# Decayed keys and both mixer outputs transposed by SyncE's transfers instead of TensorE

**Trace summary.** The page is one execution under the profiler, slowest core; times in us unless marked ns, Lnnn a source line. Parts: engine busy times, 40 slices in busy tenths (PEclk is TensorE's granted clock), DMA queues, the critical chain, the costliest instruction groups (busy, mean ns, idle before and its releaser), DMA issues.

```text
span 2464.3 us, 41255 instructions; the slowest of 8 cores (2459.7 to 2464.3 us)
## 1 busy us (share of the span) xinstructions
PE 2412.5 (98%) x13010; PEld 1165.2 (47%) x13256; DVE 1246.9 (51%) x2049; ACT 775.3 (31%) x1828; POOL 441.4 (18%) x629
## 2 busy tenths in 40 slices
PE   7999999999999899999999999999999999999998
PEld 4544444444444444444444444444445445444553
DVE  1141423233234655756756756756657557566524
ACT  2111111111114235335335245145155154154110
POOL 2001011111010312313213212212113123123000
PEclk9999999999999999999999999999999999999999
DMA  9989856373767984596763654844745745745531
GB/s 155 171 187 240 160 111 150 78 148 83 144 97 245 253 238 147 170 265 186 204 208 128 200 188 132 230 156 149 220 146 167 217 138 176 214 144 156 179 112 60
DMA packets 231137, 415.86 MB, mean 169 GB/s; under 512 B 119552, under 2 KB 140288, under 8 KB 229632
## 3 DMA queue, kind: packets, MB, share of 16 engines
q1 hardware_dynamic: 216432, 362.73, 48.7%
q0 software_dynamic: 14496, 50.47, 14.4%
HBM read 351.01 MB, written 114.56 MB: 189 GB/s over the span
## 4 chain that ended last, share of the span: by engine, by line
PE 96%; DMA 1%; issue 1%; DVE 1%; SPq 0%; POOL 0%; ACT 0%; another core or an unknown queue 0%; POOLq 0%; DVEq 0%; ACTq 0%
PE ps L500 48%; PE ps L528 25%; PE ps L549 7%; PE ps L586 5%; PE ps L670 5%; PE ps L506 2%; PE ps L603 1%; PE ps L614 1%; PE ps L560 1%; DMA R<-w13a 1%; DMA R<-st_in 0%; DMA R<-win_b 0%; PE ps L655 0%; PE ps L658 0%; PE ps L646 0%
## 5 line engine op out<-in xcount | busy, mean ns | idle before, releaser
L500 PE MATMUL ps<-XT,R 128*128 128x512 bf16 x5474 | 1238.4, 379 | 12.1 <-DMA R<-w13a 2.0
L500 PEld LDWEIGHTS ps<-XT,R 128*128 128x128 bf16 x5632 | 544.3, 98 | 644.6 <-issue 12.0
L528 PE MATMUL ps<-W,HT 128*128 128x512 bf16 x2754 | 608.4, 379 | 3.3
L1091 DVE TENSOR_TENSOR HT<-SIL,ps 128x512 bf16<-128x512 f32 x352 | 242.1, 688 | 462.4 <-PE ps L500 283.6
L528 PEld LDWEIGHTS ps<-W,HT 128*128 128x128 bf16 x2816 | 275.1, 98 | 330.0
L1088 DVE SCALAR_TENSOR_TENSOR SIL<-SIL,ps 128x512 f32<-128x512 f32 x198 | 135.8, 686 | 355.3 <-PE ps L500 281.6
L825 ACT ACTIVATE SIL<-ps 128x512 f32<-128x512 f32 x154 | 91.9, 597 | 438.5 <-PE ps L500 438.5
L1103 DVE SCALAR_TENSOR_TENSOR XR<-ps,XR 128x512 f32<-128x512 f32 x198 | 132.4, 687 | 188.9 <-PE ps L528 126.4
L823 ACT ACTIVATE SIL<-ps 128x512 f32<-128x512 f32 x198 | 119.7, 604 | 282.4 <-PE ps L500 277.1
L549 PE MATMUL ps<-XM,R 128*128 128x512 bf16 x814 | 186.5, 379 | 0.9
L844 ACT CAST XB<-XR 128x1024 bf16<-128x1024 f32 x66 | 68.7, 1041 | 374.5 <-DVE XR L1117 366.1
(11 more groups left out here) (189 smaller groups left out, 1735.9 us busy)
## 6 DMA issues: line engine op xcount, KB each, us to landing
R<-w13b_b SPq DMA_DIRECT2D x176, 512.0 KB, 3.8
R<-win_b SPq DMA_DIRECT2D x99, 512.0 KB, 5.0
x_d<-XR SPq DMA_DIRECT2D x66, 512.0 KB, 3.8
XR<-x_d SPq DMA_DIRECT2D x66, 512.0 KB, 5.0
R<-w13a_b SPq DMA_DIRECT2D x41, 512.0 KB, 4.8
R<-wout_b SPq DMA_DIRECT2D x36, 512.0 KB, 5.8
XR<-xin SPq DMA_DIRECT2D x33, 512.0 KB, 5.0
y<-XR SPq DMA_DIRECT2D x33, 512.0 KB, 4.0
```

Of the source, the lines that this page charges most:

```text
L500: x = e.matmul(ps[pr + i][:], lhsT=R4[:, sl, kc, i * 128:(i + 1) * 128], rhs=XT[:, kc, :], start=(kc == 0), stop=(kc == 7))
L528: x = e.matmul(ps[b][:], lhsT=hTs[u > 0][:, j, :] if m == S else HT[:, j, m * 128:(m + 1) * 128], rhs=W2[:, j * 1024 + h * 512:j * 1024 + ...
L1091: e.tensor_tensor(out=HT[:, j, :], in0=SIL[j % 2][:], in1=ps[pr + 1][:], op=ALU.mult).then_inc(v_f.h, v_f.t((u, j)))
```

**Timings so far.**

| | us |
|---|---|
| timed, median of 3 | 2953.91 |
| timed, each | 2666.63, 2956.65, 2953.91 |
| profiled execution | 2465.89 |
| its span, slowest core | 2464.3 |
| spans of the 8 cores | 2459.7 to 2464.3 |
| TensorE matmul busy | 2412.5 (98%) |
| VectorE / ScalarE / GpSimd busy | 1246.9 / 775.3 / 441.4 |

**Reference program.**

```python
# one decoder layer; D_MODEL 1024, D_FF 2816, 8 attention heads of 64, 2 kv heads,
# window 128, 4 HGRN2 heads of 128 x 128
x = LN1(ALPHA * x + 0.5 * swiglu(x, ffn1_w13, ffn1_w2))
x = LN2(ALPHA * x + mixer(x))
x = LN3(ALPHA * x + 0.5 * swiglu(x, ffn2_w13, ffn2_w2))

def mixer(h):
    qa, ka, va, hq, hf, hi, hg = split(h @ w_in)
    oa = rms_norm(sliding_window_attention(qa, ka, va, sinks), attn_norm_g)
    f = lb + (1 - lb) * sigmoid(hf)
    oh, S = hgrn2(silu(hq), 1 - f, hi, log(f), S0)     # per chunk:
    #   S = exp(b_last) * S + (k * exp(b_last - b))^T @ v      (the decayed keys)
    oh = rms_norm(oh, hgrn_norm_g) * silu(hg)
    return concat([oa, oh]) @ w_out, S
```

**Change tried.** The decayed keys (KPS) go to KTOK, and the attention output (OAN) and HGRN2 output (OHN) to XM, by `dma_start_transpose` on SyncE from SBUF to SBUF; TensorE's transposes and ScalarE's copies for them are gone (the sample tile's keys stay as they were). KTOK and OHN get two buffers each. The output projections of blocks 0, 2 and 3 move from slots 15, 21, 23 to 16, 22, 24, with the steps behind them; a part of the row loads, the loads of the next tile's XM and its first weights move one slot later.

```diff
--- before.py
+++ after.py
@@ -84,25 +84,26 @@
     p[5] = [("q", t, 2), ("q", t, 3), ("kq", t)]
     p[6] = [("sc", t, 0, 0), ("hg", t, 0), ("hg", t, 1), ("qq", t), ("kp", t, 0), ("kp", t, 1)]
     p[7] = [("sc", t, 0, 1), ("hg", t, 2), ("hi", t, 0), ("kp", t, 2), ("kp", t, 3)]
-    p[8] = [("pv", t, 0, 0), ("hi", t, 1), ("hi", t, 2)]
-    p[9] = [("pv", t, 0, 1), ("sc", t, 1, 0), ("as", t, 0), ("hi", t, 3)]
+    p[8] = [("pv", t, 0, 0), ("hi", t, 1), ("hi", t, 2), ("kt", t, 0)]
+    p[9] = [("pv", t, 0, 1), ("sc", t, 1, 0), ("as", t, 0), ("hi", t, 3), ("kt", t, 1)]
     p[10] = [("ka", t, 0), ("sc", t, 1, 1), ("ub", t, 0)]
-    p[11] = [("ou", t, 0), ("pv", t, 1, 0), ("ub", t, 1), ("sr", t, 0), ("ga", t, 0)]
+    p[11] = [("ou", t, 0), ("pv", t, 1, 0), ("ub", t, 1), ("sr", t, 0), ("ga", t, 0), ("kt", t, 2)]
     p[12] = [("pv", t, 1, 1), ("sc", t, 2, 0), ("as", t, 1), ("hg", t, 3)]
     p[13] = [("ka", t, 1), ("sc", t, 2, 1), ("on", t, 0)]
-    p[14] = [("ou", t, 1), ("pv", t, 2, 0), ("ub", t, 2), ("tr", t, 0), ("sr", t, 1), ("ga", t, 1)]
-    p[15] = [("pv", t, 2, 1), ("w", t, 0), ("as", t, 2), ("on", t, 1), ("R2", t, 0)]
-    p[16] = [("sc", t, 3, 0), ("tr", t, 1)]
+    p[14] = [("ou", t, 1), ("pv", t, 2, 0), ("ub", t, 2), ("tr", t, 0), ("sr", t, 1), ("ga", t, 1), ("kt", t, 3)]
+    p[15] = [("pv", t, 2, 1), ("as", t, 2), ("on", t, 1)]
+    p[16] = [("sc", t, 3, 0), ("w", t, 0), ("R2", t, 0), ("tr", t, 1)]
     p[17] = [("ka", t, 2), ("sc", t, 3, 1), ("N2", t, 0)]
     p[18] = [("ou", t, 2), ("ub", t, 3), ("w", t, 1), ("sr", t, 2), ("ga", t, 2), ("S2", t, 0), ("C2", t, 0), ("R2", t, 1)]
     p[19] = [("pv", t, 3, 0), ("ka", t, 3), ("on", t, 2), ("N2", t, 1)]
     p[20] = [("pv", t, 3, 1), ("ou", t, 3), ("tr", t, 2), ("as", t, 3), ("sr", t, 3), ("ga", t, 3), ("S2", t, 1), ("C2", t, 1)]
-    p[21] = [("w", t, 2), ("on", t, 3), ("R2", t, 2)]
-    p[22] = [("X2", t, 0), ("tr", t, 3), ("N2", t, 2)]
-    p[23] = [("w", t, 3), ("X2", t, 1), ("S2", t, 2), ("C2", t, 2), ("R2", t, 3)]
-    p[24] = [("X2", t, 2), ("N2", t, 3)]
-    p[25] = [("S2", t, 3), ("C2", t, 3)]
-    p[26] = [("X2", t, 3)]
+    p[21] = [("on", t, 3)]
+    p[22] = [("w", t, 2), ("R2", t, 2), ("tr", t, 3), ("X2", t, 0), ("N2", t, 2)]
+    p[23] = [("X2", t, 1), ("S2", t, 2), ("C2", t, 2)]
+    p[24] = [("w", t, 3), ("R2", t, 3), ("X2", t, 2)]
+    p[25] = [("N2", t, 3)]
+    p[26] = [("S2", t, 3), ("C2", t, 3)]
+    p[27] = [("X2", t, 3)]
     return p
 
 
@@ -190,7 +191,7 @@
             f = where[("S" + k[1:], a, m)]
             if ("C" + k[1:], a, m) in where:
                 f = max(f, where[("C" + k[1:], a, m)])
-            at(min(f + 1, 479), ("L", n))
+            at(min(f + (2 if f % 30 == 20 else 1), 479), ("L", n))
     return P, uses
 
 
@@ -328,6 +329,7 @@
     LG = [rg.f(512) for _ in range(2)]
     BB = [rg.f(512) for _ in range(2)]
     KPS = [R[:, TF0 + 512 * i:TF0 + 512 * (i + 1)].rearrange("p (h t) -> p h t", h=4) for i in range(4)]
+    KTOK = [R[:, TF0 + 2048 + 512 * i:TF0 + 2048 + 512 * (i + 1)].rearrange("p (h t) -> p h t", h=4) for i in range(2)]
     HQ = rg.b(4, 512)
     KH = rg.b(4, 512)
     PB0 = rg.o
@@ -336,13 +338,12 @@
     VT = rg.b(4, 512)
     TF += [R[:, rg.o + 1024 * i:rg.o + 1024 * (i + 1)].bitcast(F32) for i in range(2)]
     GG = rg.b(4, 512)
-    KTOK = rg.b(4, 128)
     AM = rg.b(4, 128)
     OA = rg.f(512)
     LG += [R[:, rg.o + 1024 * i:rg.o + 1024 * (i + 1)].bitcast(F32) for i in range(2)]
     OAN = [rg.b(512) for _ in range(4)]
     GR = rg.f(512)
-    OHN = rg.b(512)
+    OHN = [rg.b(512) for _ in range(2)]
     SF = rg.f(4, 128)
     UB = rg.b(4, 128)
     KVT = OA[:, 0:256]
@@ -420,6 +421,8 @@
     d_lna, d_lnb = [sig(f"d_lna{i}", 16) for i in range(2)], [sig(f"d_lnb{i}", 16) for i in range(2)]
     d_kv = [sig(f"d_kv{i}", 16) for i in range(2)]
     d_stp = sig("d_stp", 16)
+    d_ta, d_th = [sig(f"d_ta{i}", 16) for i in range(2)], [sig(f"d_th{i}", 16) for i in range(2)]
+    d_kt = [sig(f"d_kt{i}", 16) for i in range(2)]
     d_ks = [sig(f"d_ks{i}", 16) for i in range(2)]
     d_kc = [sig(f"d_kc{i}", 16) for i in range(2)]
     d_cv = [sig(f"d_cv{i}", 16) for i in range(2)]
@@ -617,11 +620,6 @@
 
         def ka(t, m):
             blk = slice(m * 128, (m + 1) * 128)
-            b = nb(("kt", t, m), (a_m, ("kt", t, m)))
-            e.wait_ge(g_m.h, g_m["kp", t, m])
-            for h in range(4):
-                x = e.transpose(psb[b][:, h * 128:(h + 1) * 128], KPS[m][:, h, :], identb[:])
-            x.then_inc(p_m.h, p_m.t(("kt", t, m)))
             b = nb(("am", t, m), (v_m, ("am", t, m)))
             if m == 0:
                 e.wait_ge(v_m.h, v_m["qq", t, 3])
@@ -634,9 +632,9 @@
             first = t % 4 == 0 and m == 0
             b = nb(("up", t, m), (v_m, ("s", t, m, 3)))
             e.wait_ge(a_m.h, a_m["hi", t, m])
-            e.wait_ge(a_m.h, a_m["kt", t, m])
+            e.wait_ge(d_kt[m % 2].h, d_kt[m % 2][t, m])
             for h in range(4):
-                x = e.matmul(ps[b][:, h * 128:(h + 1) * 128], lhsT=KTOK[:, h, :], rhs=VT[:, m, h * 128:(h + 1) * 128], start=True, stop=True)
+                x = e.matmul(ps[b][:, h * 128:(h + 1) * 128], lhsT=KTOK[m % 2][:, h, :], rhs=VT[:, m, h * 128:(h + 1) * 128], start=True, stop=True)
             x.then_inc(p_m.h, p_m.t(("up", t, m)))
             b = nb(("o", t, m), (a_m, ("os", t, m)))
             e.wait_ge(v_m.h, v_m["am", t, m])
@@ -648,18 +646,9 @@
                     x = e.matmul(ps[b][:, h * 128:(h + 1) * 128], lhsT=HQ[:, h, blk], rhs=UB[:, h, :], start=False, stop=True)
             x.then_inc(p_m.h, p_m.t(("o", t, m)))
 
-        def tr(t, m):
-            b = nb(("tr", t, m), (a_m, ("tr", t, m)))
-            e.wait_ge(g_m.h, g_m["oan", t, m])
-            for c in range(4):
-                e.transpose(psb[b][:, c * 128:(c + 1) * 128], (sOAN if t == TS else OAN[m])[:, c * 128:(c + 1) * 128], identb[:])
-            e.wait_ge(v_m.h, v_m["on", t, m])
-            for c in range(4):
-                x = e.transpose(psb[b][:, 512 + c * 128:640 + c * 128], (sOHN if t == TS else OHN)[:, c * 128:(c + 1) * 128], identb[:])
-            x.then_inc(p_m.h, p_m.t(("tr", t, m)))
-
         def w(t, m):
-            e.wait_ge(a_m.h, a_m["tr", t, m])
+            e.wait_ge(d_ta[m % 2].h, d_ta[m % 2][t, m])
+            e.wait_ge(d_th[m % 2].h, d_th[m % 2][t, m])
             if m == 0:
                 for i in range(4):
                     weights(t, f"wo{i}")
@@ -790,7 +779,7 @@
             x.then_inc(p_m.h, p_m.t(("o", TS, 0)))
 
         steps = {"k": k, "v": v, "kvo": kvo, "q": q, "hf": hf, "hq": hq, "hi": hi, "hg": hg,
-                 "sc": sc, "pv": pv, "ka": ka, "ou": ou, "tr": tr, "w": w, "sk": sk, "skv": skv, "sq": sq, "shf": shf, "shq": shq,
+                 "sc": sc, "pv": pv, "ka": ka, "ou": ou, "w": w, "sk": sk, "skv": skv, "sq": sq, "shf": shf, "shq": shq,
                  "shi": shi, "shg": shg, "skt": skt, "ssc": ssc, "spv": spv, "soa": soa, "ska": ska, "sav": sav, "sst": sst, "sot": sot}
         e.wait_ge(d_c[0].h, d_c[0][0])
         for m in range(5):
@@ -947,10 +936,6 @@
             e.wait_ge(v_m.h, v_m["oa", t, m, 1])
             e.activation(out=(sOAN if t == TS else OAN[m]), in_=o, func=AF.Square, accum_out=sm[:, 0:1]).then_inc(a_m.h, a_m.t(("as", t, m)))
 
-        def ka(t, m):
-            e.wait_ge(p_m.h, p_m["kt", t, m])
-            e.copy(out=KTOK[:].rearrange("p h t -> p (h t)"), in_=psb[bk("kt", t, m)][:, 0:512]).then_inc(a_m.h, a_m.t(("kt", t, m)))
-
         def squares(t, m, o, junk):
             for h in range(4):
                 e.activation(out=junk[:, h * 128:(h + 1) * 128], in_=o[:, h * 128:(h + 1) * 128], func=AF.Square,
@@ -965,10 +950,6 @@
                 e.wait_ge(v_m.h, v_m[("on", t, m - 1) if m else ("on", t - 1, 3)])
             e.wait_ge(a_m.h, a_m["os", t, m])
             squares(t, m, OS[m % 2], GR)
-
-        def tr(t, m):
-            e.wait_ge(p_m.h, p_m["tr", t, m])
-            e.copy(out=XM[:, :, m * 128:(m + 1) * 128], in_=psb[bk("tr", t, m)][:].rearrange("p (k t) -> p k t", k=8)).then_inc(a_m.h, a_m.t(("tr", t, m)))
 
         def sk():
             e.wait_ge(p_m.h, p_m["sk",])
@@ -1057,7 +1038,7 @@
             squares(TS, 0, ps[bk("o", TS, 0)], sGR)
 
         steps = {"C": c1, "C2": c2, "carry": carry, "k": k, "v": v, "kvo": kvo, "q": q, "hf": hf, "ln": ln,
-                 "ex": ex, "hq": hq, "hi": hi, "hg": hg, "sc": sc, "as": as_, "ka": ka, "ou": ou, "sr": sq_, "tr": tr, "sk": sk, "skv": skv, "sq": sq,
+                 "ex": ex, "hq": hq, "hi": hi, "hg": hg, "sc": sc, "as": as_, "ou": ou, "sr": sq_, "sk": sk, "skv": skv, "sq": sq,
                  "shf": shf, "shq": shq, "sln": sln, "sex": sex, "shi": shi, "shg": shg, "skt": skt, "ssc": ssc, "soc": soc, "ska": ska,
                  "sst": sst, "soh": soh, "sot": sot}
         OAF = OA
@@ -1232,9 +1213,10 @@
 
         def on(t, m):
             e.wait_ge(g_m.h, g_m["gr", t, m])
```

(31 more changed lines are left out.)

**Predicted.** TensorE, busy for 98% of the profiled span, was taken to bound the kernel. 22 us gained less 8 us for late inputs made 14 us of 2466 (0.6%); scaled to the timed median of 2954: 2936 us, range 2640 to 2985.

**Outcome.** Run time went up by 1.8%.

| | before | after |
|---|---|---|
| timed, median, us | 2570.76 (6 runs, 2471.02 to 2956.65) | 2517.20 (6 runs, 2513.27 to 2664.43) |
| ratio to the kernel before | | 1.0178, 95% interval 1.0166 to 1.0189 |
| profiled execution, us | 2465.89 | 2515.92 |
| spans of the 8 cores, us | 2459.7 to 2464.3 | 2494.8 to 2514.3 |

The medians can't be compared as they stand, because in some runs (the three timed first among them) the cores of a die ran at a lower clock; the ratio leaves those out, and the other three runs of the kernel before took 2471 to 2475 us.

A forecast was written before the change was run, and what follows sets the result against it.

The forecast's parts named there:

- The sign: Whole kernel: faster by 14 us of 2466, 0.6%; chances: over 2% faster 0.21, within 2% 0.61, over 2% slower 0.18.
- The gain of 22 us from TensorE: TensorE's transposes: 98 groups of four removed, each worth about 0.22 us and not its pipelined 0.39, making 21.6 us.
- Late inputs at a tile's end, charged 1 us per tile: Next tile's last transposed input and last feed-forward input: each one slot (4.8 us) later, charged 8 us over eight tiles.
- the forecast's own rows: Profile rows at a tile's end: last transposed input issued at 1412.06 for 3.68 us, read by TensorE from 1424.90 on.
- "Few stalls" at the transfers: 98 added transfers: few stalls, as keys have about three slots (15 us) and outputs two (about 10 us).
- the way to be slower: SyncE's in-order queue: transposes delay weight loads, TensorE dry about 3 us in each of 32 blocks, net loss about 82 us.
- The time in microseconds: Timed run: the 0.6% gain scaled to the timed median of 2954 us gives about 2936, range 2640 to 2985.

**Why the prediction was wrong.**

**The sign.** Forecast was a gain of 14 us (0.6%): 22 us of transposes off TensorE, less 8 us for inputs that come late at the end of a tile. The kernel became 1.8% slower (ratio 1.0178, interval 1.0166 to 1.0189). The main cause is the later plan, and in it the inputs of the next tile's mixer, issued 7 us later. With TensorE's transposes kept and only the plan changed, the kernel was already at 1.0142 (1.0096 to 1.0188), waiting 11.3 to 21.2 us a core for these inputs. With only their issue moved forward (slots 25, 25, 26, 27 in place of 25 to 28) the changed kernel took 2482.96 us, ratio 1.0057: that takes away two thirds of the loss. The earlier plan was no way out as it stood: with the transfers and the plan of before the ratio was 1.0200 (1.0175 to 1.0226), with TensorE waiting at the output projections.

**The gain of 22 us from TensorE: right.** A group of four transposes costs its step of 0.22 us, not its busy time of 0.39. With inputs and state store moved and the last edit (squares behind the tanh, sample projection one slot later), the units of tiles 0, 2, 3, 4, 5 and 6 were 2.7 us shorter than before (176.6 to 173.9, 177.5 to 174.8, 178.3 to 175.6), and 12 transposes in each of four blocks are 12 groups of 0.22, or 2.6 us; tile 7 gained 3.1, and only tile 1 did not show it. It was not lost, it was outweighed.

**Late inputs at a tile's end, charged 1 us per tile: mis-sized.** This is the step that failed. The place was named, but the move was taken as one slot, 4.8 us. By the forecast's own rows that would have left no wait: issued at 1412.06, landed about 6 us later, 4.8 us later still is 1423, and TensorE read the input from 1424.90 on. The transfer moved by 7 us, from 9.6 to 2.7 us before the unit's start (medians), because SyncE's queue has more ahead of it: a weight load and a row load that used to follow it, and other steps that moved a slot later too. With the input put back in slot 27 it was still issued only 5.8 us before the start; the slot alone was 3.1 us of the 6.9. In one tile read closely it took 7.2 us to land, and 1.6 + 3.5 us were at hand before it was wanted, so 2 us are missing. Moving the inputs forward gave back 23.8 us over seven tiles, 3.4 us per tile. With 24 us in place of 8 the sum would have been about even; the rest of the loss is in the items below, most of which the sum left out.

**No charge for the clock: missed.** Of the 3.4 us only a part is idle time. Behind a wait of 2.40 us sixteen matmuls took 5.30 us in place of 3.62, behind one of 3.95 us 6.17 us, with the granted clock at half speed (1.2 GHz) for a part of them. Of the 41 waits of 2 to 4 us at the mixer's first and its output projections in the changed kernel (all cores), 35 were followed by sixteen matmuls of 5.0 to 6.6 us, the other six by ones at or near full speed. The profile of the changed kernel shows 45.4 to 65.5 us at half clock per core, that of before 6.3 to 13.1 us. The Trainium skill says in "TensorE: Matmul & The Clock Gate", Part 1, that the clock has a full and a half level and that half is where it goes when the engine idles; the granted clock of 0.5 behind these waits agrees.

**"Few stalls" at the transfers: right for the keys and in six tiles of eight, wrong in tiles 3 and 7 and in the sample tile.** TensorE never waited for the keys. In tiles 3 and 7 SyncE sat 9.3 us on a wait for the last state update before it could issue the transfers of the mixer's outputs behind it. The forecast had named the ordered queue as the way to be slower, but for the length of the transposes' issue, and at 3 us in all 32 blocks; it was 2.8 to 5.3 us in three places. The store moved from slot 19 to 21 took 2482.96 us to 2469.90. The Trainium skill says in "DMA: Bandwidth & Descriptors" (section "Anatomy of one DMA — SWDGE (gpsimd) path") that a semaphore wait is spent on the issuing sequencer, before the transfer is dispatched; the 9.3 us without an issue agree. The forecast gave all outputs two slots between transfer and projection, but the sample tile's had kept one, and TensorE waited 3.0 to 5.3 us there: a slot more took unit 6 from 159.6 to 154.4 us.

**The wait before the down matmuls: not in the sum.** Moving block 2's projection out of slot 21 let TensorE run into the down matmuls, whose last operand comes from a tanh that ScalarE reached 6.8 us after the slice's matmuls had begun. It cost 8.9 us a core. With the squares behind the tanh it was gone. With the plan changed alone it was 3.5 us a core; why it is longer with the transfers is not shown.

**The time in microseconds: off in its base.** The forecast of 2936 us took 0.6% off a timed median of 2954 us, although the profiled execution, at a granted clock of 0.998, had taken 2465.89; that was the number to start from. The range of 2640 to 2985 reached down to the shortest timed run, 2667, but not to the profiled one. Three further timings of the kernel before gave 2471 to 2475 us, and the range did not hold the measured 2517.

**The account,** by the lengths of units 6 to 14 (medians of the cores): the change made them 38.2 us longer, 7.4 in the sample tile's unit and 30.8 in the tiles'. One repair on top of the other, the inputs issued earlier took back 23.2 us, the state store moved 11.5, and the squares and the sample tile's projection moved 16.1 (5.2 of it in the sample tile's unit). That leaves them 12.6 us shorter than before, where the transposes alone would make them about 22 us shorter. The 9 us between are in unit 8 (tile 1's mixer), 181.8 us where 175.0 would be expected, and in the sample tile's unit, 154.4 where 151.4 would be. In unit 8 most cores wait 2.0 to 4.6 us for feed-forward weights in the slice ahead of block 0's output projection. This wait comes with the later plan and not with the transfers. On most cores it is there in all five kernels that have block 0's projection in slot 16, the one with TensorE's transposes included (1.0 to 2.7 us), and on none in the two that have it in slot 15. Why unit 8 alone has it, and what makes up the rest, no experiment shows.

**What to carry over.**

A transfer in place of a transpose is paid in lead time. For each piece of work that moves later, read from the trace three numbers: when its input is issued, how long it takes to land, when it is wanted; if the slack is less than the shift, charge the difference. Take the shift from the order of the queue and not from the plan alone: one slot of 4.8 us became 7 us here, because more came to stand ahead of the transfer in the queue. To each wait of TensorE of 2 to 4 us add the slow matmuls behind it, here 1.4 to 2.9 us in most cases. In an in-order queue look for every old wait that was harmless because nothing urgent stood behind it, before something urgent is put there; and scale a forecast by an execution whose clock you can see.

**What the runs showed of the hardware.**

A transposing transfer of 128 KB from SBUF to SBUF held the SyncE queue for 1.2 us and landed after 4.0 to 4.3 us (medians), where one of 256 KB from DRAM took 6.4 us. 98 of them did not raise the median time of the transfers beside them (weights of the second feed-forward 3.8 us to landing before and after, inputs from DRAM 6.2 and 6.4), though one input of the changed kernel took 21.2 us, where the longest of any core before took 10.2. With the transfers kept and all the waits treated above moved out of the way, the kernel took 0.9939 (0.9915 to 0.9963) of the kernel before.
